# A two-layer decoder trunk on eight cores: pooling sums split between two engines, sums of squares as two bf16 terms, and the causal edge as a minimum on VectorE

### Which function is being tuned?

```python
h = rms_norm(x, norm_mix_g[layer])
q, k, v, u, gates = jnp.split(h @ w_in[layer], splits, axis=-1)
y_a = moba_attention(q, k, v) @ w_branch_a[layer]
y_b = multiscale_pool(u, w_pool[layer], pool_scale[layer]) @ w_branch_b[layer]
merged = g[:, :, 0] * y_a + g[:, :, 1] * y_b          # g = sigmoid(gates)
x = x + merged @ w_out[layer]
h = rms_norm(x, norm_ffn_g[layer])
x = x + conv_gated_mlp(h, w_up[layer], conv_w[layer], conv_b[layer], w_down[layer])
```

```python
window_sum = cs[:, 1:] - cs[:, lo, g_idx]              # lo = max(t + 1 - window, 0)
mixed = (window_sum / count[None, :, :, None] - uf).astype(u.dtype)
```

### What does the change do?

Five things change together.

1. The causal edge. `tri` becomes 3.0e38 where the key is allowed and 0 elsewhere. The mask matmuls (L651) go. A new item `M` on VectorE takes the minimum of `Pt` and `tri` in place after the exponential: for a diagonal step with three tiles one instruction over the first two (2 x 128 columns) and one over the third; for the other diagonal step one of 128 columns. `M` of s-1 is entered after `E` of s, and `V` of a diagonal step waits for it.
2. Values later. `V` of s-2 (it was s-1) closes step s, and `Pt` has five buffers.
3. Pooling. `ub` has three buffers; the copy waits for `Umix` of u-3 and `Uhalo` of u-2, and the planner enters it only when `Umix` of u-3 is past by its own reckoning. `Uhalo`, `Uadd` and `Umix` of groups 0 and 1 (`SPLIT` = 2) run on VectorE at 0.55 of the cost, with one `scalar_tensor_tensor` for scaling and subtraction. `tA` and `tB` stay one pair. `STEP` is 1.3.
4. Sums of squares. GpSimd sums tiles 0 to 6 for chunks 0 to 2 and 0 to 4 for chunk 3 (`SUMMED`), then writes the total as two bf16 terms, `parts`: a rounding copy and the remainder. `stat` multiplies bf16 ones with both and with the tiles left. `stat` of chunk 0, 1 and 2 stands after `m` = 3, 3 and 2 of the next chunk (`STATS`), and the eight rows of `scale_rows` are spread over the `m` that follow.
5. `RING` is 8.

```diff
-RING = 9
+RING = 8
+SPLIT = 2
+SUMMED = (6, 6, 6, 4)
+STATS = (9, 3, 3, 2)
-STEP = 1.35
+STEP = 1.3
...
-            engine = "pool" if kind[0] == "U" else "dve"
-            if only is None and kind != "GB" and (kind[0] in full or load[engine] + COST.get(kind, 0.0) > room):
+            cost = COST.get(kind, 0.0) * (0.55 if kind[0] == "U" and args[0] < SPLIT else 1.0)
+            engine = "pool" if kind[0] == "U" and args[0] >= SPLIT else "dve"
+            if only is None and kind != "GB" and (kind[0] in full or load[engine] + cost > room):
...
-            if kind == "Ou" and args[2] >= 2 and not {("Umix", args[2] - 2), ("Uhalo", args[2] - 1)} <= placed:
+            if kind == "Ou" and args[2] >= 3 and placed.get(("Umix", args[2] - 3), 1000000) > now + 40 * (only is not None):
...
+        if s > 0 and steps[s - 1][5][0][0] >= 4 * steps[s - 1][1]:
+            order.append(("M", s - 1))
+            load["dve"] += 0.6
...
-        if s > 0:
-            values(s - 1)
+        if s > 1:
+            values(s - 2)
+    order.append(("M", len(steps) - 1))
+    values(len(steps) - 2)
     values(len(steps) - 1)
...
-                        if 2 <= kc <= 5:
+                        if 2 <= kc <= last:
...
+                        if kc == last:
+                            if c > 0:
+                                pool.wait_ge("stat", n, c - 1)
+                            pool.wait_ge("sum", n, c, last)
+                            g.tensor_copy(parts[:, 0, :], total[:, :]).then_inc(pool.sem, pool.mark("high", n, c))
+                            pool.wait_ge("high", n, c)
+                            g.tensor_tensor(parts[:, 1, :], total[:, :], parts[:, 0, :], ALU.subtract).then_inc(
+                                pool.sem, pool.mark("split", n, c))
...
-                    pe.wait_ge("sum", n, c, 5)
-                    t.matmul(bank(b), onesf, total[:, :], start=True, stop=False)
-                    for kc in (6, 7):
+                    pe.wait_ge("split", n, c)
+                    for k in range(2):
+                        ins = t.matmul(bank(b), ones, parts[:, k, :], start=(k == 0), stop=(k == 1 and SUMMED[c] == 7))
+                    if SUMMED[c] < 7:
+                        for kc in range(SUMMED[c] + 1, 8):
...
-                            if diag:
-                                ins = t.matmul(ps[:, a:a + 128], ident, tri, start=False, stop=True,
-                                               skip_group_check=True)
...
+                    if kind == "M":
+                        s = item[1]
+                        segs = steps[s][5]
+                        dve.wait_ge("cb")
+                        dve.wait_ge("E", l, s)
+                        if len(segs) > 1:
+                            first2 = Pt[:, s % 5, :].rearrange("p (a q) -> p a q", a=2)[:, :, 0:128]
+                            v.tensor_tensor(first2, first2, tri.unsqueeze(1).to_broadcast([128, 2, 128]), ALU.min).then_inc(
+                                dve.sem, dve.mark("M", l, s))
+                        a = segs[-1][1]
+                        v.tensor_tensor(Pt[:, s % 5, a:a + 128], Pt[:, s % 5, a:a + 128], tri, ALU.min).then_inc(
+                            dve.sem, dve.mark("M", l, s))
...
+                    elif kind == "Uadd" and item[1] < SPLIT:
+                        m, c, u, j, d = item[1:]
+                        src = (ub[:, u % 3, :], tA, tB)[0 if j == 0 else 1 + (j - 1) % 2]
+                        dst = (tA, tB)[j % 2]
+                        lo = 2 * d - 1
+                        if j == 0:
+                            dve.wait_ge("Uhalo", l, u)
+                            if u > 0:
+                                dve.wait_ge("Umixed", l, u - 1)
...
+                        v.scalar_tensor_tensor(pooledT[:, m, chunk(c)], src[:, 16:528], 1.0 / WINS[m], ub[:, u % 3, 16:528],
+                                               ALU.mult, ALU.subtract).then_inc(dve.sem, dve.mark("Umix", l, m, c))
...
-                        if 2 <= m <= 5 and c > 0:
-                            scale_rows(n, c - 1, 2 * m - 4, 2 * m - 2)
+                        if c > 0 and m > STATS[c]:
+                            k, n_left = m - STATS[c] - 1, 7 - STATS[c]
+                            scale_rows(n, c - 1, 8 * k // n_left, 8 * (k + 1) // n_left)
```

More of the change, by code:

```diff
@@ L123, in attention_order @@
     held = {}
-    placed = set()
+    placed = {}
     load = {"dve": 0.0, "pool": 0.0}
@@ L170, in due @@
                 if kind[0] == "U":
-                    placed.add((kind, args[2]))
+                    placed[kind, args[2]] = now + (load[engine] + cost) / STEP
                 if kind == "Gc":
                     waiting.append((now + LAG_GB, "GB", args))
-            load[engine] += COST.get(kind, 0.0)
+            load[engine] += cost
             waiting.remove(item)
@@ L442, in sums @@
                 for c in range(NCH):
+                    last = SUMMED[c]
                     for kc in range(8):
@@ L476, in pool_program @@
                             refill(1)
-                    elif kind == "Uhalo":
+                    elif kind == "Uhalo" and item[1] >= SPLIT:
                         m, c, u = item[1:]
@@ L497, in pool_program @@
                             pool.sem, pool.mark("Uadd", l, u, j))
-                    elif kind == "Umix":
+                    elif kind == "Umix" and item[1] >= SPLIT:
                         m, c, u, j = item[1:]
@@ L580, in stat @@
                 else:
[L581 to L586 removed]
+                    pe.wait_ge("split", n, c)
[3 more added lines that the diff above has]
+                        for kc in range(SUMMED[c] + 1, 8):
+                            pe.wait_ge("sq", n, c, kc)
+                            ins = t.matmul(bank(b), ones, sq[:, c % 2, kc, :], start=False, stop=(kc == 7))
                 ins.then_inc(pe.sem, pe.mark("stat", n, c))
@@ L754, in between_norms @@
             def between_norms(n, c, m):
-                if m == 1 and c > 0:
+                if c > 0 and m == STATS[c]:
                     stat(n, c - 1)
@@ L882, in mixer @@
                         segs = steps[s][5]
-                        w, sl, pi = sum(x[2] for x in segs), s % 2, s % 4
+                        w, sl, pi = sum(x[2] for x in segs), s % 2, s % 5
                         act.wait_ge("S", l, s)
-                        if s >= 4:
-                            act.wait_ge("V", l, s - 4)
+                        if s >= 5:
+                            act.wait_ge("V", l, s - 5)
                         a.activation(Pt[:, pi, 0:w], ps[:, sl * 1024:sl * 1024 + w], AF.Exp, scale=0.125).then_inc(
@@ L1025, in mixer @@
                     kind = item[0]
-                    if kind == "V" and steps[item[1]][4]:
+                    if kind == "M":
[10 more added lines that the diff above has]
+                            dve.sem, dve.mark("M", l, s))
+                    elif kind == "V" and steps[item[1]][4]:
                         s, ob = item[1:]
@@ L1207, in host_consts @@
     q = np.arange(128)[None, :]
-    cbm[:, CB_TRI:CB_TRI + 128] = np.where(key <= q, 0.0, NEG).astype(np.float32)
+    cbm[:, CB_TRI:CB_TRI + 128] = np.where(key <= q, 3.0e38, 0.0).astype(np.float32)
     n = np.arange(8)
```

66 lines of the change are left out of this document (44 added, 22 removed).

### What did one profiled run look like?

The page is one execution under the profiler, slowest core; times in us unless marked ns, Lnnn a source line. Parts: engine busy times, 40 slices in busy tenths (PEclk is TensorE's granted clock), DMA queues, the critical chain, the costliest instruction groups (busy, mean ns, idle before and its releaser), DMA issues.

```text
span 1904.8 us, 30740 instructions; the slowest of 8 cores (1900.5 to 1904.8 us)
## 1 busy us (share of the span) xinstructions
PE 1840.5 (97%) x11456; PEld 908.9 (48%) x11456; DVE 1082.6 (57%) x1435; ACT 840.3 (44%) x1004; POOL 600.3 (32%) x594
## 2 busy tenths in 40 slices
PE   5999899999999999999999998999999999999997
PEld 2666544444444444444456664444444444444443
DVE  4655423335777467567774444333467764775767
ACT  5677662223444044034447776522244421431444
POOL 1033580103434034134422228401143421431443
PEclk9999999999999999999999999999999999999999
DMA  8302112221322222222041121122222222122114
GB/s 221 61 16 40 29 18 34 36 48 17 56 33 44 39 35 35 44 34 40 11 68 24 23 36 29 26 34 46 38 24 49 39 39 39 32 41 45 32 25 177
DMA packets 56065, 83.74 MB, mean 44 GB/s; under 512 B 21728, under 2 KB 25952, under 8 KB 55904
## 3 DMA queue, kind: packets, MB, share of 16 engines
q0 software_dynamic: 33760, 60.42, 20.5%
q1 hardware_dynamic: 22160, 21.35, 3.8%
HBM read 129.57 MB, written 8.39 MB: 72 GB/s over the span
## 4 chain that ended last, share of the span: by engine, by line
PE 88%; POOL 4%; DVE 2%; issue 2%; ACT 1%; DMA 1%; SPq 1%; DVEq 0%; POOLq 0%; ACTq 0%
PE ps L592 49%; PE ps L785 15%; PE ps L770 6%; PE ps L647 5%; PE ps L741 3%; PE ps L748 3%; PE ps L599 3%; PE ps L667 3%; DMA xs<-xt 1%; POOL pooledT L506 1%; POOL tA L496 1%; PE ps L583 1%; POOL tB L496 1%; DVE hs L982 1%; POOL tA L503 1%
## 5 line engine op out<-in xcount | busy, mean ns | idle before, releaser
L592 PE MATMUL ps<-hs,ring 128*128 128x512 bf16 x4608 | 1049.3, 381 | 21.6 <-DVE ub L1060 7.0
L592 PEld LDWEIGHTS ps<-hs,ring 128*128 128x128 bf16 x4608 | 447.5, 98 | 556.4 <-issue 36.8
L887 ACT ACTIVATE Pt<-ps 128x1024 bf16<-128x1024 f32 x320 | 278.9, 894 | 108.1 <-PE ps L647 61.5
L436 POOL TENSOR_TENSOR hid<-tg,tv 128x1024 bf16<-128x1024 f32 x82 | 193.1, 2355 | 363.0 <-DVE tv L1161 363.0
L785 PE MATMUL ps<-hid,ring 128*128 128x512 bf16 x1408 | 305.8, 379 | 0.1
L1161 DVE SCALAR_TENSOR_TENSOR tg<-ps,pv,tg 128x1024 f32<-128x1024 f32 (+2 forms) x176 | 225.7, 1283 | 97.3 <-ACT tg L950 87.7
L1161 DVE SCALAR_TENSOR_TENSOR tv<-ps,pv,tv 128x1024 f32<-128x1024 f32 (+2 forms) x176 | 225.7, 1282 | 69.9 <-ACT tv L950 60.7
L950 ACT ACTIVATE tg<-ps,pv 128x1024 f32<-128x1024 f32 x88 | 105.8, 1203 | 323.0 <-PE ps L592 323.0
L785 PEld LDWEIGHTS ps<-hid,ring 128*128 128x128 bf16 x1408 | 137.5, 98 | 166.7 <-issue 2.0
L950 ACT ACTIVATE tv<-ps,pv 128x1024 f32<-128x1024 f32 x88 | 105.9, 1204 | 189.1 <-PE ps L592 189.1
L647 PE MATMUL ps<-qz,kz 72*128 72x512 bf16 (+3 forms) x640 | 177.7, 347 | 5.7 <-ACT Pt L887 4.5
(11 more groups left out here) (86 smaller groups left out, 1491.9 us busy)
## 6 DMA issues: line engine op xcount, KB each, us to landing
ring<-w_up POOLq DMA_DIRECT2D x88, 256.0 KB, 3.7
ring<-w_in POOLq DMA_DIRECT2D x64, 256.0 KB, 4.5
xs<-xt SPq DMA_DIRECT2D x16, 512.0 KB, 17.3
yt<-yst SPq DMA_DIRECT2D x16, 512.0 KB, 2.7
ring<-w_down POOLq DMA_DIRECT2D x32, 224.0 KB, 3.8
ring<-w_ab POOLq DMA_DIRECT2D x16, 256.0 KB, 5.6
ring<-w_out POOLq DMA_DIRECT2D x16, 256.0 KB, 4.9
ring<-w_down POOLq DMA_DIRECT2D x16, 256.0 KB, 4.0
```

Source lines behind the costliest of these rows:

```text
L436: g.tensor_tensor(hid[:, i - FPASS[p][0], hf * 1024:(hf + 1) * 1024], tg[:, hf, :], tv[:, hf, :], ALU.mult).then_inc(pool.sem, pool.mark(" ...
L592: ins = t.matmul(bank(b), w[:, kc, :], hs[:, c, kc, :], start=(kc == 0), stop=(kc == 7))
L887: a.activation(Pt[:, pi, 0:w], ps[:, sl * 1024:sl * 1024 + w], AF.Exp, scale=0.125).then_inc(act.sem, act.mark("E", l, s))
```

### How long did it take before?

| | before |
|---|---|
| median of 3 runs | 1905.35 us (1904.38 to 1906.13) |
| profiled execution | 1905.87 us, span of its slowest core 1904.8 us |
| PE busy | 1840.5 us, 97% |
| DVE busy | 1082.6 us, 57% |
| ACT busy | 840.3 us, 44% |
| POOL busy | 600.3 us, 32% |
| granted PE clock, mean of a core | 0.993 to 0.995 |

### What did the forecast say?

TensorE, busy 97% of the span, was taken as the limit, waiting for VectorE in the attention's last quarter. 1905.87 less 11.2 (attentions) and 8.7 (norms) gave 1886.0, as median 1885.4; own range 1879 to 1891, wider range 1870 to 1898.

### What happened to the run time?

New time over old: 0.9905, so faster.

The changed kernel takes 1887.1 us (median of 4 runs, 1886.3 to 1889.2) against 1905.4 for the kernel before (median of 3 runs): a ratio of 0.9905, with a 95% interval of 0.9891 to 0.9919. The forecast was 1885.4 and the range 1870 to 1898, so time and sign came out as forecast. The experiments show that the agreement is in good part luck: two of the terms behind the sum were far off, in opposite directions.

What follows compares the result with a forecast made beforehand.

Steps and rivals of the forecast that it cites:

- Sums of squares: Four norms: bf16 stats of 0.66 and 1.10 us for 1.29, saving 8.7 us in sum.
- end before its last square: Norms, last chunk: GpSimd's four sums, copy and subtraction would be finished before that chunk's last square.
- Masks off TensorE: Attention diagonal steps: 256 mask matmuls of 0.06 us go, 15.4 us in all; 6.2 us a layer counted.
- Pooling: Attention's last quarter: later waits for GpSimd go, 3.0 us a layer, plus net 0.1 around block 8.
- the hold at block 8: Near step 138: VectorE's first sum of block 8 waits for GpSimd's block 7; TensorE stalls 6.7 us instead of 4.5.
- Minima: VectorE, diagonal steps: 36 us of added work; lateness costs TensorE 3.0 us a layer, plus 0.7 at the end.
- The term for the end: Attention's last steps: value matmuls of 158 and 159 follow the last exponentials and minima uncovered, 0.7 us a layer.
- VectorE half idle: Attention: argument against minima being late in most rankings; VectorE was busy 22.5 of 48 us.
- the price of 3.0 us a layer: Boundaries between head pairs where GpSimd pools: 2 us of TensorE wait at each of two, less overlap; ends 0 and 8.
- minima late in most rankings: Rival, attention: late minima cost 8 us a layer instead of 3, giving 1895.4 us; chance 0.22.
- No hold: Rival: block 8's first sum meets a finished block 7, a layer gains 12.7 us, giving 1871.3 us; chance 0.24.
- The 0.20 us a diagonal step: Rival, 128 diagonal steps: minimum becomes TensorE's limit, deciding from 0.20 us each; 0.35 gives 1924 us; chance 0.09.

Runs made afterwards that it cites:

- norm_alone: The kernel before with only the changed sums of squares (two bf16 terms, new places of stats and scaled rows): 1897.2 us, ratio 0.9957.
- the two experiments with later values and transposes: Changed kernel with value matmuls three steps behind, 1894.1 us; the same with the ranking's transposes four steps behind instead of two, 1899.7 us.
- masks_tensor_pool_vector: Changed kernel with mask matmuls back on TensorE, no minimum, and all sixteen pooling blocks on VectorE: 1879.1 us, ratio 0.9861.

### Why was the prediction right, and where it was not?

The time is right because errors cancel: the minimum cost 10.7 us more than forecast, while the values a step later gave 7.1 that were forecast as nothing, and the masks' removal 1.9 more than forecast.

| part | forecast, us | measured, us | from |
|---|---|---|---|
| sums of squares | -8.7 | -8.7 | norm_alone, 1905.9 to 1897.2 |
| third buffer, sums on VectorE, the planner's constants, eight weight buffers | -6.2 | -6.8 | to 1890.4 |
| values a step later, by itself | 0 | -7.1 | to 1883.3 |
| mask matmuls off TensorE, with the list's change | -12.4 | -14.3 | to 1869.0 |
| minimum on VectorE | +7.4 | +18.1 | to 1887.1 |
| sum | -19.9 | -18.8 | |

The forecast column is the prediction's own: 6.2 us of masks a layer, 3.0 and 0.1 for the pooling, 3.0 and 0.7 for the minima, each twice. The measured parts are taken in this order and would share out differently in another: with all blocks on VectorE the masks measure 7.0 and the minimum 13.9.

**Sums of squares**: right in size and working. The matmuls took what was forecast; the waits for `xs` are gone. The rounding copy took 0.61 us, below the 1.1 taken and inside its bounds. The last norm's third chunk waited only 0.2 us, but its last one 0.5 us for the parts and 0.7 for squares, where "end before its last square" had been said. This cost next to nothing, as the kernel before had waited 1.2 us in the same place for its total:

```profile
1893.47 1.10 PE L583 MATMUL ps<-total,pv 128*128 128x512 f32 x2 [1.21 <-POOL total L455]
```

Why the norm stretches gained 7.9 us in the changed kernel and not 8.7 was not followed further.

**Masks off TensorE**: the work was counted rightly, 14.4 and 15.2 us in the two pairs of kernels for 15.4. What their removal is worth was 14.3 us with the split pooling, more than the 12.4 forecast with six pairs of steps a layer swallowed by the stall near block 8, and 7.0 with all blocks on VectorE. That TensorE's waits grow when its work goes elsewhere than at block 8 was not in the forecast.

**Pooling**: right in sum; the planner's order came as worked out, and the later waits of 0.3, 1.6 and 1.1 us of the earlier trace rows went but for one of 0.34. Within it the hold at block 8 was wrong, 1.28 and 2.03 us in the two layers and not 6.7. The hold was placed rightly and priced on a TensorE that had met no other wait; in the first layer it had met 2.9 us of them in the five places.

**Values a step later**: a wrong step. The prediction counted the edit only as slack for the minimum. By itself it is worth 7.1 us, mostly as shorter waits of TensorE (17.3 to 10.8 us); that it does so by putting more TensorE work ahead of each reader of VectorE and ScalarE is the likely reading.

**Minima**: the term that was mis-sized most, 18.1 us for 7.4. The load was: 63.8 us busy for 36 forecast, as the ones beside GpSimd are long, and another 25.7 us in which the minimum stood on VectorE for ScalarE's exponentials with the ranking and the evictions queued behind it; what each of the two adds to the 18.1 was not separated. TensorE's waits by the minimum's name are only 11.2 us, 3.3 of them the two holds; the rest of the price stands under other names and in the clock. The term for the end was near: 2.0 us for 1.4. The prediction named the queue behind a late minimum on TensorE, and not the one behind a waiting minimum on VectorE. "VectorE half idle" held for an average stretch and not for those with a ranking, where the two experiments with later values and transposes found no room. The prediction's weighing of the shared ports was on the right side: a minimum of 128 columns took up to 1.49 us beside GpSimd and at most 0.23 without it. With the rule of the Trainium skill (SBUF — State Buffer, "SBUF: two separate sides"), that a VectorE operation with two SBUF inputs and a GpSimd operation that reads SBUF shut each other out of a shared port pair, these two numbers agree. But the price of 3.0 us a layer for it, and for all else, was too low by half or more.

Of the rivals, "minima late in most rankings" (1895.4) described the mechanism best, with 16 us and the end's 1.4 for the 18.1, and missed the offset from later values. "No hold" (1871.3) is wrong by its mechanism; that its time is near what the kernel without any minimum takes is chance. The 0.20 us a diagonal step from which the change would have lost was not reached: 18.1 us over 128 steps is 0.14, and 0.06 had been forecast.

What stays open: why the step from two to three behind changes nothing clear without the minimum and loses 7.0 us with it was seen as waits and a lower clock, not separated further; a planner that knows the minimum's wait as well as its length was not tried. A kernel without GpSimd's sums and with a different place for the minimum in VectorE's queue was not tried either.

### What carries over to other kernels?

Price an instruction that is moved to an in-order engine by its own time, by the time that it stands there for its input, and by what is queued behind it in the fullest stretch, not in the average one; here 0.06 us a matmul on the limiting engine was cheaper than a 0.2 us minimum on an engine with 38% of its time free. Price a change of order alone as an edit of its own: one more step between a producer and its reader was worth 7 us with nothing else changed. When a wait disappears and the time does not, list the waits again before moving the next one. And when an experiment's edit changes a planner's load, look at the list it makes before giving the difference to one cause.

### What did the runs show that was not expected?

- A bf16 minimum of 128 columns takes 0.205 to 0.226 us and one of 256 columns 0.27 to 0.29, but up to 1.49 and 1.18 us beside GpSimd's operations on f32 sums: about seven and four times, for an operation whose inputs are small.
- The rounding copy of 512 f32 columns to bf16 on GpSimd takes 0.61 us, while a sum or difference of the same columns takes 1.16: half of it, with one input for two.
- A wait of TensorE of 2.16 us is followed by two stretches of 2 us at a mean granted clock of 0.69 and 0.50. That is 1.6 us of work. Over both attentions the clock costs 6.0 us in the changed kernel and nothing in masks_tensor_pool_vector.
- Leaving GpSimd out of the pooling made every minimum short and left the kernel's time within 1.1 us.
- The same 256 mask matmuls cost 14.3 us in one kernel and 7.0 in another, with 14 to 15 us of work of their own in both.
